# Hybrid decoder step on one core: samples' shift and scale rows in a home of their own, late masks in their own events, the samples' output product in column groups, broadcast rows over four units

## Chip, cores and metric

One Trainium2 chip, one core. The metric is the device time of one launch in microseconds (us).

## What is computed

One layer (DEPTH 1) for two groups that share weights: a prompt of 512 positions and 8 running samples of one position each, D_MODEL 1024.

```python
def layer(x, c, ...):
    mod = silu(c) @ w_mod + b_mod
    sh1, sc1, g1, sh2, sc2, g2 = split(mod, 6)
    m, st = token_mixers(modulate(x, sh1, sc1), ...)   # 8 gated-delta heads, 8 forgetting-attention heads, then @ w_out
    x = x + g1[:, None, :] * m
    x = x + g2[:, None, :] * peer(modulate(x, sh2, sc2), ...)
    return x, st

def gated_delta_chunked(q, k, v, g, beta, s0):   # in chunks: a triangular system of each head
    A = where(strict, bc[..., :, None] * einsum('nbhcd,nbhed->nbhce', kc, kc) * decay, 0.0)
    sol = triangular_solve(A, rhs, lower=True, unit_diagonal=True)

def peer(h, wq, subkeys, pu, pv):                # 8 heads, the best 16 of 128 x 128 experts each
    q = (xb @ wq).reshape(blk, 8, 2, 128)
    s = einsum('thpc,hpnc->thpn', q, subkeys)
    sv, si = top_k(s, 16)                        # of each half, then of the 16 x 16 sums
    act = gelu(einsum('thkd,td->thk', pu[eidx], xb)) * gate
    return einsum('thk,khd->td', act, pv[eidx])
```

`modulate(x, shift, scale)` is the RMS norm of x times (1 + scale) plus shift; the scale and shift rows are one row for the prompt and one row for each sample.

## The kernel before

All arithmetic is float32. The prompt's 512 positions are four tiles of 128. The first 600 us hold the modulation rows, the input projections, the convolution, attention, the samples' delta rule and the delta rule of tile 0. From then on the kernel is one long loop over **events**.

**The expert loop.** A unit is one tile and one of 8 heads; it has 16 events, one for each chosen expert of every position. There are 32 units, and after unit 27 a short unit of 8 events for the samples: 520 events. In each event POOL issues `gather(g)` (L2431): 128 rows of `peer_uv` of 8 KB each, 1 MiB, into one of eight buffers `UV`. Before it issues gather g it waits until PE has used the rows of g - 8 (`v_used`). DVE does `dot(e)` (L2191), the 1024 products and sum of 128 rows; then one step of the `picks` of the unit two ahead (L2092 to L2165: max, max_index, match_replace, one-hot compare, product, sum), and then the slot of the event before. ScalarE does `gelu` for two events at once, after the second one's dot (L1380, L1387), and makes the scaled diagonals (L1370). PE multiplies the value half of the rows by the diagonal, two events behind: in the first three tiles `value_pair` for two events at once with a stationary of 64 columns, later `value_step`.

**Slots.** Everything else that tiles 1 to 3 need is an ordered list that is laid over the events, one slot to an event: `delta_slots()` (L423) for the delta rule, then `post_slots(tile)` for the output projection (`wo`), norm and turns, query projection (`wq`) and scores. All four engines and SP's queue walk the same list; ScalarE and DVE take the slot of event e - 1 in event e. `("rest", 6)` is an empty slot. In tile 3 the eight samples ride along: their `wo` slots share the event of tile 3's. The weight matrices stream through two buffers `W` of 2 MiB.

**Delta rule of a late tile.** For each half hb of the heads: `decay` (exponents on DVE, exp on ScalarE), `product` (PE: two products of 4 x 128x128; DVE `decayed`, L1934, multiplies both by the decay matrix), and `mask(i, hb, lv)` (L1945): the matrix masked for level lv of the blockwise inversion, two buffers `M0`, `M1`. The solve of level lv reads mask lv. Masks 0 and 1 are made in the `product` slot, mask lv + 2 in the `solve` slot of lv. In the solve slot of level 0 DVE also does `first_level` (L1951, L1954).

**Output projection.** `mix_part(t, c, w, ks)` (L879) adds the products of two of eight k blocks for one half c of the 1024 columns. The samples' rows are the eight columns `HT[:, k, 512:520]`, used as a stationary of 8 columns with 512 moving ones. `mix_out(t, c)` (L2030) on DVE waits for the last of them, multiplies PSUM by the gate row g1 and adds to x; after c = 1 it sums the squares. `norm_second` (L2026) then applies norm, scale `SC2` and shift `SH2`. For the samples, `SH2[0:8]` and `SC2[0:8]` are overwritten with their own rows, after the norm of tile 3 has used the prompt's; SP loads them in the slot `("rest", 2)`.

**Broadcast rows.** The samples' unit needs each sample's h row on all 128 partitions: `sample_row(t, half)`, a matmul with a one-hot stationary (8 rows, 512 columns) and a ScalarE copy into `H2B`, 16 in all, one in every second event of units 24 and 25 (`rows_at`).

Of the kernel before, what the change touches and what calls it, by code (L numbers as in the profile page):

```python
# [13 lines left out]
P = 128  # L14
# [41 lines left out]
def hybrid_decoder_step(nc, a, o):  # L56

    ctx = ExitStack()
    with ctx:
# [170 lines left out]
        GATS = part(R1, 12216, 64, t=4, n=16)  # L230
        H2B = part(R2, 0, 8192, n=NB, d=D_MODEL)
        def h2_rows(t):
            return H2[t % 2] if t < TILES else HS2[0:NB, :]
# [189 lines left out]
        def delta_slots():  # L423

            slots = [("tokens", 0), ("tokens", 1), ("pairs", 0), ("pairs", 1)]
            slots += [(kind, hb) for kind in ("decay", "product") for hb in range(2)] + [("rest", 6)] * 3
            for lv in range(7):
                slots += [("solve", lv, hb) for hb in range(2)]
                slots += [(name, lv, hb) for hb in range(2) for name in ("X", "Y") if 0 < lv < 6 or lv and name == "Y"]
                slots += [("rest", 6)] if lv == 0 else []  # L430
            slots += [("wt",), ("rest", 6), ("vn",), ("rest", 6), ("o",), ("dS",), ("out", 0), ("out", 1), ("out", 2), ("out", 3), ("rest", 6), ("oT",)]
            return slots
# [39 lines left out]
        def rows_at(e):  # L472

            n, s_ = step_at(e)
            x = (n - 24) * 8 + s_ // 2 if n in (24, 25) and s_ % 2 == 0 else None
            return [divmod(x, 2)] if x is not None else []
# [5 lines left out]
        def _(pe):  # L482
# [396 lines left out]
            def mix_part(t, c, w, ks, last=None):  # L879
# [8 lines left out]
                last = last or (last is None and t > 0 and ks[-1] == KT - 1)  # L888
                b = banks[job_of[job][0]]
                for k in ks:  # L890
                    end = last and k == ks[-1]
# [208 lines left out]
        def _(act):  # L1100
# [303 lines left out]
            gates(0)  # L1404

            def post_slot(i, kind, c=0, j=0, q=0):

                if kind == "rest" and c in (0, 1):
                    if c == 0:
# [54 lines left out]
        def _(dve):  # L1464
# [561 lines left out]
            def norm_second(name, t):  # L2026
                n = P if t < 4 else NB
                norm_apply(nth_norm(name), x1_rows(t), h2_rows(t), SH2[0:n], SC2[0:n], squares_of(t, n))

            def mix_out(t, c):  # L2030
# [3 lines left out]
                if c == 0:  # L2034
# [4 lines left out]
                    if t == 4:  # L2039
                        dve.wait_ge(S("g1_in"), 32)  # L2040
                b = full_bank(dve, ("wo", c, t))
                tmp, x = h2_rows(t)[:, cs], x1_rows(t)[:, cs]
                V.tensor_tensor(tmp, b[0:n, :], g1[0:n, cs], ALU.mult).then_inc(free(("wo", c, t)), 1)
                job_read(dve, ("wo", c, t))
                step(V.tensor_tensor(x, x, tmp, ALU.add))
# [213 lines left out]
            def post_slot(i, kind, c=0, j=0, q=0):  # L2259
# [13 lines left out]
                elif kind == "product":  # L2273
                    decayed(i, c)
                    mask(i, c, 0)
                    mask(i, c, 1)
                elif kind == "solve" and c < 5:
# [165 lines left out]
        def _(sp):  # L2443
# [250 lines left out]
            def post_slot(i, kind, c=0, j=0, q=0):  # L2694
# [11 lines left out]
                elif kind == "oT":  # L2706
# [3 lines left out]
                    else:  # L2710
                        load(G1S[0:NB], mod_d[1:9, 2 * D_MODEL:3 * D_MODEL], "g1_in")
                        tile_in(4)
                        sp.wait_ge(S("state"), 9)
                        for r_ in range(2):
                            store(o["delta_prompt"][0, 0].rearrange("(j a) d e -> a d j e", a=2)[r_], ST[r_ * HD:r_ * HD + HD, :, r_ * HD:r_ * HD + HD], "results_out")
                elif kind == "rest" and c == 2 and i == TILES - 1:
                    sp.wait_ge(S("h_ready"), nth_h2(3) + 1)
                    for x, dst in enumerate((SH2, SC2)):
                        load(dst[0:NB], mod_d[1:9, (3 + x) * D_MODEL:(4 + x) * D_MODEL], "mv2_in")
                elif kind == "turn" and c == 4 and j == 0:  # L2720
# [62 lines left out]
```

## Time and profile before

| | |
|---|---|
| median of the runs | 2068.96 us (3 runs, 2068.7 to 2069.58) |
| the profiled execution | 2057.48 us, span of the profile 2055.6 us |
| PE busy | 1652.5 us, 80% of the span |
| DVE busy | 1345.8 us, 65% |
| POOL busy | 813.5 us, 40% |
| ScalarE busy | 667.4 us, 32% |
| moved by DMA | 729.19 MB, mean 355 GB/s; the gathers 545.82 MB of it |
| DMA share, 610 to 2034 us | 1.01 of the 16 DMA engines |

The busy shares are means over stages that differ. In the expert loop what counts is where the DMA share falls, and which engine stood still just before. Times of rows are microseconds from the span's start. PE counts two records to a float32 matmul.

### The profile page before, as it was taken

Reading aid. Unit: us, or ns where it says so; the run is one execution under the profiler, and the core shown is the slowest. Engines: PE = TensorE matmul, PEld = TensorE weight load, DVE = VectorE, ACT = ScalarE, POOL = GpSimd, SP = SyncE. Lnnn points to the kernel's source line nnn. Section 1 sums busy time; section 2 is a strip of 40 time slices with the busy share of each in tenths; the row PEclk is TensorE's granted clock in tenths of the full one; section 3 lists DMA queues with packets and bytes.
Section 4 is the critical chain, followed back from the end, with each engine's and each line's share of the span. In section 5 each row is a group of like instructions: output and inputs, shape, how many; then the busy total and the mean of one; then the engine's idle time right before and its main releaser. Section 6 shows DMA issues by size and latency. Waiting matters only on the chain.

```text
span 2055.6 us, 25881 instructions
## 1 busy us (share of the span) xinstructions
PE 1652.5 (80%) x8176; PEld 868.3 (42%) x8176; DVE 1345.8 (65%) x3086; ACT 667.4 (32%) x1955; POOL 813.5 (40%) x604
## 2 busy tenths in 40 slices
PE   6999988887978996776799677669978778977776
PEld 4546446554655552343355234325523442322232
DVE  4245766564468876656887665688757668676754
ACT  2111222211134452323355232335523333432332
POOL 0188673123014452434454233434424334444341
PEclk9999999888989997888799889889988999999999
DMA  8378644887689999999999999999999999999996
GB/s 300 110 265 284 216 159 154 306 278 227 221 311 414 404 416 412 414 415 422 377 406 421 413 413 415 421 397 401 421 389 362 416 419 416 421 422 422 421 409 280
DMA packets 168824, 729.19 MB, mean 355 GB/s; under 512 B 17621, under 2 KB 18470, under 8 KB 101986
## 3 DMA queue, kind: packets, MB, share of 16 engines
q0 software_dynamic: 75024, 545.82, 64.5%
q1 hardware_dynamic: 93666, 181.73, 25.6%
q8 instruction: 66, 1.08, 0.2%
q14 instruction: 68, 0.56, 0.1%
HBM read 718.50 MB, written 9.09 MB: 354 GB/s over the span
## 4 chain that ended last, share of the span: by engine, by line
PE 42%; DMA 30%; DVE 13%; issue 5%; SPq 4%; ACT 4%; POOL 1%; DVEq 0%; POOLq 0%; ACTq 0%
PE bank L484 41%; DMA R<-in_peer_uv,R 17%; DMA RING<-in_peer_uv,R 5%; DMA R<-in_w_out 5%; DVE RING L2191 3%; SPq L2445 3%; DVE R L2191 2%; DMA R<-in_peer_wq 2%; SPq L2504 2%; ACT R L1370 1%; PE bank L491 1%; POOL R L2431 1%; DMA RING<-in_w_mod 1%; DVE R L1945 1%; DMA R<-in_cache_v 1%
## 5 line engine op out<-in xcount | busy, mean ns | idle before, releaser
L2431 POOL DMA_INDIRECT RING<-in_peer_uv,R x390 | 441.3, 1131 | 693.6 <-PE bank L484 571.4
L484 PE MATMUL bank<-RING,R 128*64 128x512 f32 (+2 forms) x1560 | 519.0, 672 | 209.9 <-ACT R L1370 201.7
L2191 DVE SCALAR_TENSOR_TENSOR RING<-RING,MV 128x1024 f32<-128x1024 f32 x288 | 351.2, 1222 | 175.0 <-DMA RING<-in_peer_uv,R 165.5
L484 PE MATMUL bank<-R 128*128 128x128 f32 (+5 forms) x2184 | 391.8, 377 | 82.5 <-ACT R L1370 72.4
L484 PEld LDWEIGHTS bank<-RING,R 128*64 128x64 f32 (+2 forms) x1560 | 157.2, 160 | 472.8 <-issue 460.5
L484 PEld LDWEIGHTS bank<-R 128*128 128x128 f32 (+2 forms) x2184 | 253.0, 183 | 244.1 <-issue 235.5
L1380 ACT ACTIVATE R<-R 128x2 f32<-128x2 f32 x256 | 51.8, 202 | 715.7 <-DVE RING L2191 575.6
L2431 POOL DMA_INDIRECT R<-in_peer_uv,R x130 | 150.5, 1157 | 218.2 <-PE bank L484 200.9
L2191 DVE SCALAR_TENSOR_TENSOR R<-R,MV 128x1024 f32<-128x1024 f32 x96 | 117.4, 1223 | 58.3 <-DMA R<-in_peer_uv,R 56.6
L2191 DVE SCALAR_TENSOR_TENSOR RING<-RING,R 128x1024 f32<-128x1024 f32 x96 | 117.3, 1222 | 51.6 <-DMA RING<-in_peer_uv,R 46.3
L484 PEld LDWEIGHTS bank<-HT,R 128*128 128x128 f32 x1024 | 125.7, 199 | 56.2 <-issue 56.2
L484 PE MATMUL bank<-HT,RING 128*128 128x512 f32 x320 | 141.0, 598 | 0.0
L484 PE MATMUL bank<-HT,R 128*128 128x128 f32 (+1 forms) x1024 | 136.8, 289 | 2.9 <-DMA R<-in_peer_wq 2.8
L2355 POOL TENSOR_TENSOR MV<-MV,RING 128x2048 f32<-128x2048 f32 x22 | 99.3, 4525 | 86.7 <-DMA RING<-samp_d 55.3
L484 PE MATMUL bank<-R,HT 128*128 128x64 f32 (+4 forms) x320 | 108.2, 477 | 25.5 <-DMA R<-in_w_out 25.5
L1387 ACT ACTIVATE R<-R 128x1 f32<-128x1 f32 x512 | 122.8, 286 | 8.4
L484 PE MATMUL bank<-RING,HT 128*8 128x128 f32 (+5 forms) x768 | 108.6, 347 | 5.4 <-ACT HT L1120 3.7
L1370 ACT ACTIVATE R<-hide_q,R 128x64 f32<-128x64 f32 x384 | 110.0, 333 | 0.0
L484 PE MATMUL bank<-R,ident 128*128 128x512 f32 (+3 forms) x228 | 99.3, 537 | 0.1
L484 PEld LDWEIGHTS bank<-HT,RING 128*128 128x128 f32 x320 | 60.4, 192 | 72.0 <-issue 72.0
L484 PEld LDWEIGHTS bank<-R,HT 128*128 128x128 f32 (+1 forms) x320 | 51.1, 207 | 83.3 <-issue 75.5
L484 PEld LDWEIGHTS bank<-RING,HT 128*8 128x8 f32 (+1 forms) x768 | 64.8, 141 | 46.2 <-issue 44.6
(332 smaller groups left out, 1821.1 us busy)
## 6 DMA issues: line engine op xcount, KB each, us to landing
R<-in_peer_wq SPq DMA_DIRECT2D x16, 2048.0 KB
RING<-in_w_mod SPq DMA_DIRECT2D x12, 2048.0 KB, 8.0
MV<-in_cache_k SPq DMA_DIRECT2D x88, 256.0 KB, 3.7
R<-in_cache_v SPq DMA_DIRECT2D x84, 256.0 KB, 3.7
R<-in_w_out SPq DMA_DIRECT2D x6, 2048.0 KB
MV<-in_cache_v SPq DMA_DIRECT2D x44, 256.0 KB, 3.7
RING<-in_w_in SPq DMA_DIRECT2D x5, 2048.0 KB, 10.1
R<-in_cache_k SPq DMA_DIRECT2D x40, 256.0 KB, 3.5
```

Source lines behind the costliest of these rows:

```text
L484: i = nc.tensor.matmul(out, lhsT, rhs, start=start, stop=stop, **k)
L491: i = nc.tensor.transpose(out, in_, ident[0:n, 0:n])
L1370: A(dst[:, k % 4, :], ones_, ACT.Copy, scale=AG[:, n % 4, s_:s_ + 1]).then_inc(S("diagonal"), 1)
L1380: A(AG[:, n % 4, s_:s_ + 2], DOT[:, n % 4, s_:s_ + 2], ACT.Gelu).then_inc(S("gelu"), 1)
L1387: A(AG[:, n % 4, x:x + 1], AG[:, n % 4, x:x + 1], ACT.Copy, scale=gate).then_inc(S("weights"), 1)
L1945: V.tensor_tensor(M, AT, level[:, lv:lv + 1, :].to_broadcast([P, 4, P]), ALU.mult).then_inc(S(f"level{hb}"), 1)
L2191: V.scalar_tensor_tensor(u, u, 1.0, H2HIGH if s_ % 2 and n < PAIRED * PH else H2[n // PH % 2], ALU.mult, ALU.mult, accum_out=DOT[:, n % 4, ...
L2355: T(k, k, QB[:, n // 4 % 2:n // 4 % 2 + 1, :].to_broadcast([P, 4, 512]), ALU.mult).then_inc(S("kprod"), 1)
L2431: nc.gpsimd.indirect_dma_start(UV[g % UN], None, a["peer_uv"][0], bass.IndirectOffsetOnAxis(ap=idx, axis=0)).then_inc(S(f"uv_in{g % UN}"), 16)
L2445: sp.dma_start(dst, src, **k).then_inc(S(sem), 16)
L2504: return [sp.value_load(PTB[0:1, 4 * n + g:4 * n + g + 1], min_val=0, max_val=a["cache_k"].shape[1] - 1) for g in range(4)]
```

## The change

Four edits. (1) The delta slots of a late tile: `product` of a half does only the decay products, and the masks of levels 0 and 1 have a slot each behind it; the three rests after the products go, a rest comes between the two solves of level 0, so a tile has 62 slots of this kind instead of 60, and all that follows is two events later. (2) The samples' shift and scale rows get a place in `HT` (columns of tiles 0 and 1, which are free by then) and are loaded in the slot `oT` of tile 3. (3) The samples' part of `mix_part` becomes four matmuls of 128 columns for each k, whose outputs lie in the four groups of 32 partitions of the bank; ScalarE copies the four blocks to `HS2` (`sample_mix`), and DVE multiplies from there. (4) `rows_at` spreads the 16 broadcast rows over units 24 to 27, one in every fourth event.

```diff
+        SH2S, SC2S = HT[0:NB, :, 0:P], HT[0:NB, :, P:2 * P]
...
-            slots += [(kind, hb) for kind in ("decay", "product") for hb in range(2)] + [("rest", 6)] * 3
+            slots += [("decay", 0), ("decay", 1)]
+            slots += [s_ for hb in range(2) for s_ in (("product", hb), ("mask", 0, hb), ("mask", 1, hb))]
             for lv in range(7):
-                slots += [("solve", lv, hb) for hb in range(2)]
+                slots += [("solve", lv, 0), ("rest", 6), ("solve", lv, 1)] if lv == 0 else [("solve", lv, hb) for hb in range(2)]
...
-            x = (n - 24) * 8 + s_ // 2 if n in (24, 25) and s_ % 2 == 0 else None
+            x = (n - 24) * 4 + s_ // 4 if n in (24, 25, 26, 27) and s_ % 4 == 1 else None
...
+                if t == 4:
+                    for k in ks:
+                        for g in range(4):
+                            mm(b[32 * g:32 * g + NB, 0:P], HT[:, k, SEQ:TOK], w[:, k, g * P:(g + 1) * P], k == 0, k == KT - 1,
+                               full(job) if k == KT - 1 and g == 3 else None)
+                    return
...
+            def sample_mix(c):
+                b = full_bank(act, ("wo", c, 4))
+                for g in range(4):
+                    at = c * 512 + g * P
+                    A(HS2[0:NB, at:at + P], b[32 * g:32 * g + NB, 0:P], ACT.Copy).then_inc(S("sample_mix"), 1)
+                act.wait_ge(S("sample_mix"), 4 * c + 4)
+                act.sem_inc(free(("wo", c, 4)), 1)
...
-                norm_apply(nth_norm(name), x1_rows(t), h2_rows(t), SH2[0:n], SC2[0:n], squares_of(t, n))
+                x, h, sh, sc = x1_rows(t), h2_rows(t), SH2[0:n], SC2[0:n]
+                if t == 4:
+                    x, h, sh, sc = x.rearrange("p (k c) -> p k c", k=KT), h.rearrange("p (k c) -> p k c", k=KT), SH2S, SC2S
+                norm_apply(nth_norm(name), x, h, sh, sc, squares_of(t, n))
...
-                b = full_bank(dve, ("wo", c, t))
...
-                V.tensor_tensor(tmp, b[0:n, :], g1[0:n, cs], ALU.mult).then_inc(free(("wo", c, t)), 1)
-                job_read(dve, ("wo", c, t))
+                if t == 4:
+                    job_read(dve, ("wo", c, t))
+                    step(V.tensor_tensor(tmp, tmp, g1[0:n, cs], ALU.mult))
+                    settle()
+                else:
+                    b = full_bank(dve, ("wo", c, t))
+                    V.tensor_tensor(tmp, b[0:n, :], g1[0:n, cs], ALU.mult).then_inc(free(("wo", c, t)), 1)
+                    job_read(dve, ("wo", c, t))
...
                 elif kind == "product":
                     decayed(i, c)
-                    mask(i, c, 0)
-                    mask(i, c, 1)
+                elif kind == "mask":
+                    mask(i, j, c)
...
                         tile_in(4)
+                        for x, dst in enumerate((SH2S, SC2S)):
+                            load(dst, mod_d[1:9, (3 + x) * D_MODEL:(4 + x) * D_MODEL].rearrange("b (k c) -> b k c", k=KT), "mv2_in")
                         sp.wait_ge(S("state"), 9)
...
-                elif kind == "rest" and c == 2 and i == TILES - 1:
-                    sp.wait_ge(S("h_ready"), nth_h2(3) + 1)
-                    for x, dst in enumerate((SH2, SC2)):
-                        load(dst[0:NB], mod_d[1:9, (3 + x) * D_MODEL:(4 + x) * D_MODEL], "mv2_in")
```

## Rows read from the trace of the kernel before

**Rows 1.** The page: DMA share in tenths, 40 slices of 51.4 us.

```profile
DMA  8378644887689999999999999999999999999996
```

**Rows 2.** Windows: busy us per engine (x instructions), granted clock, DMA share, GB/s.

```profile
610.00:2034.00 1424.00, 1116.37 (x4677) 533.84 (x4678) 1008.40 (x2476) 539.91 (x1679) 584.13 (x512) 0.91 1.01 411
1020.00:1030.00 10.00, 8.19 (x36) 3.92 (x34) 6.65 (x17) 2.95 (x11) 3.75 (x4) 0.78 0.72 276
1160.00:1170.00 10.00, 10.00 (x23) 3.79 (x22) 2.74 (x11) 0.00 (x0) 1.87 (x2) 0.79 1.01 402
1380.00:1390.00 10.00, 7.97 (x32) 3.53 (x32) 7.24 (x14) 2.32 (x10) 2.73 (x3) 0.69 0.74 293
1530.00:1540.00 10.00, 10.00 (x26) 2.39 (x24) 1.39 (x2) 0.00 (x0) 1.87 (x2) 1.00 0.96 346
1540.00:1550.00 10.00, 10.00 (x29) 2.73 (x30) 7.92 (x18) 2.32 (x10) 4.06 (x2) 1.00 0.94 344
1550.00:1560.00 10.00, 10.00 (x28) 2.54 (x26) 2.97 (x5) 0.00 (x0) 1.87 (x2) 1.00 0.83 300
1570.00:1580.00 10.00, 7.99 (x30) 2.85 (x28) 9.63 (x21) 3.58 (x13) 4.92 (x4) 0.64 0.93 327
1710.00:1780.00 70.00, 67.63 (x144) 23.49 (x144) 56.99 (x161) 31.47 (x95) 35.94 (x29) 1.00 1.01 419
```

**Rows 3.** Timeline, DVE: start, us, line, operation, count, [idle before, releaser].

```profile
1372.51 1.29 DVE L1945 TENSOR_TENSOR R<-R,level 128x512 f32<-128x512 f32 x2 [0.17 <-DVE R L1934]
1373.72 1.22 DVE L2191 SCALAR_TENSOR_TENSOR RING<-RING,R 128x1024 f32<-128x1024 f32 x1
...
1376.73 1.29 DVE L1934 TENSOR_TENSOR R<-bank,R 128x512 f32<-128x512 f32 x2 [0.22 <-DVE R L2157]
1378.20 1.29 DVE L1945 TENSOR_TENSOR R<-R,level 128x512 f32<-128x512 f32 x2 [0.18 <-DVE R L1934]
1379.41 1.22 DVE L2191 SCALAR_TENSOR_TENSOR RING<-RING,MV 128x1024 f32<-128x1024 f32 x1
...
1387.05 0.69 DVE L1951 TENSOR_TENSOR R<-ident,bank 128x512 f32<-128x512 f32 x1 [2.58 <-PE bank L484]
1387.66 0.68 DVE L1954 TENSOR_TENSOR R<-ident,R 128x512 f32<-128x512 f32 x1
1388.52 0.69 DVE L1945 TENSOR_TENSOR R<-R,level 128x512 f32<-128x512 f32 x1 [0.18 <-DVE R L1954]
```

**Rows 4.** Timeline, ScalarE: the GELU of that pair of events.

```profile
1380.67 0.20 ACT L1380 ACTIVATE R<-R 128x2 f32<-128x2 f32 x1 [8.10 <-DVE RING L2191]
```

**Rows 5.** Timeline, POOL: gathers around the hole at 1380.

```profile
1376.47 0.94 POOL L2431 DMA_INDIRECT R<-in_peer_uv,R  x1 [6.95 <-PE bank L484]
1377.71 0.94 POOL L2431 DMA_INDIRECT R<-in_peer_uv,R  x1 [0.30 <-issue]
1385.92 0.94 POOL L2431 DMA_INDIRECT RING<-in_peer_uv,R  x1 [7.27 <-PE bank L484]
```

**Rows 6.** Timeline, PE: the value product that ends the wait.

```profile
1382.01 3.68 PE L484 MATMUL bank<-RING,R 128*64 128x512 f32 x8 [5.79 <-ACT R L1370]
```

**Rows 7.** Groups of PE by form, 1482 to 1600 us (tile 3's projection).

```profile
L484 PE MATMUL bank<-RING,R 128*64 128x512 f32 x112 | 34.3, 742 | 11.4 <-ACT R L1370 11.4
L484 PE MATMUL bank<-R,HT 128*128 128x512 f32 x32 | 17.6, 678 | 5.2 <-DMA R<-in_w_out 5.2
L484 PE MATMUL bank<-R,HT 128*8 128x512 f32 x32 | 16.0, 624 | 0.0
```

**Rows 8.** Groups of PE by form, 75 to 300 us (input projections).

```profile
L484 PE MATMUL bank<-RING,HT 128*8 128x128 f32 x448 | 13.3, 273 | 0.5 <-ACT HT L1120 0.5
```

**Rows 9.** Timeline, DVE: the samples' product with the gate row, their norm.

```profile
1540.21 0.68 DVE L2043 TENSOR_TENSOR R<-bank,R 8x512 f32<-8x512 f32 x1 [0.37 <-PE bank L484]
...
1575.94 0.08 DVE L2191 DVE_READ_ACCUMULATOR RING<-RING,R 128x1 f32 x1
```

**Rows 10.** Timeline, ScalarE: score copies of tile 3 and samples.

```profile
1608.20 0.57 ACT L1341 ACTIVATE R<-bank 128x512 f32<-128x512 f32 x1
1608.67 0.57 ACT L1344 ACTIVATE R<-bank 8x512 f32<-8x512 f32 x1
```

**Rows 11.** Timeline, DVE: first step of the picks on those scores.

```profile
1623.17 0.48 DVE L2092 MAX8 R<-R 128x8 f32<-128x128 f32 x2
```

**Rows 12.** Groups of PE by form, 1700 to 1800 us: broadcast rows.

```profile
L484 PE MATMUL bank<-R,ident 8*128 8x512 f32 x32 | 19.3, 683 | 0.0
```

**Rows 13.** Timeline, SP's queue: loads from mod_d.

```profile
1569.07 9.86 SPq L2445 DMA_DIRECT2D R<-mod_d  x3
```

More of the change, by code:

```diff
@@ L1404, in _ @@
             gates(0)
+            def sample_mix(c):
[5 more added lines that the diff above has]
+                act.sem_inc(free(("wo", c, 4)), 1)
             def post_slot(i, kind, c=0, j=0, q=0):
-                if kind == "rest" and c in (0, 1):
+                if kind == "wo" and j == 4 and q == 3:
+                    sample_mix(c)
+                elif kind == "rest" and c in (0, 1):
                     if c == 0:
```

## The prediction

> **What bounds the kernel now.** I read the page's DMA row first [rows 1]: from the thirteenth slice to the last but one the 16 DMA engines are at nine tenths or more. That is the expert loop of 520 events, and the reader is to see that no engine's busy share is the point there: transfers are. The windows say it with two digits [rows 2]: from 610 to 2034 us the DMA share is 1.01, and a stretch in which nothing is missing, as 1160 or 1710 to 1780, reads the same (packets overlap, so "full" is a little over 1). So the loop lasts as long as its bytes take, plus the holes in which nothing is in flight. The second thing to see in [rows 2] are those holes, each as (1.01 minus share) x 10 us: 2.9 us at 1020, 2.7 us at 1380, and 0.5, 0.7 and 1.8 us at 1530, 1540 and 1550, then 0.8 us at 1570. These are all that this change can reach; a saving anywhere else in the loop is spent waiting for the next gathered megabyte.
>
> Then I asked what makes a hole, with the timelines of 1370 to 1390. POOL issues a gather when PE has used the rows eight events earlier (v_used), and here it stands still for 6.95 and 7.27 us [rows 5], against some 2.5 us of transfer per gather: 1 MiB at 420 GB/s. It waits for PE, and PE waits 5.79 us for ScalarE's scaled diagonal [rows 6], ScalarE 8.10 us for the second dot product of its pair [rows 4], and that dot is late because DVE is full [rows 3]: between the dot at 1373.72 and the next at 1379.41 lie the end of a pick, two products (1.29 us), two masks (1.29 us) and before the first of them the other half's two masks. So the chain is DVE, ACT, PE, POOL, DMA. The hole at 1020 is the same place one tile earlier.
>
> The holes from 1530 to 1560 are another thing: PE is busy for 10.00 of 10 us in all three [rows 2]. It is the output projection of tile 3, which has the eight sample rows with it; tile 2 does the same without samples from 1160, and there the share is 1.01 [rows 2].
>
> **Masks in their own events.** Nothing is removed: four masks of 0.69 us a tile remain on DVE. What moves: the event of product 0 loses two masks (1.29 us with their overlap), the next event loses product 1 and its two masks (from 1376.73 to 1379.41, and 0.22 us of wait before) and gets one mask. The dot of 1379.41 therefore starts 1.29 + 2.9 - 0.69 = 3.5 us earlier, at about 1375.9, and with it ACT, the pair of value products on PE and the gather that was issued at 1385.92 [rows 3 to 6]. The hole begins when the gathers issued at 1376.47 and 1377.71 are through, and it is 2.7 us wide, so 3.5 us cover it. What is late next: product 1 now comes two events later, and the first solve of each half one to two events later, with a rest between the halves instead of three before them. A solve of level 0 costs DVE three passes of 0.69 us [rows 3] beside a dot of 1.22 us, 3.3 us in an event of some 2.5 us, and a rest behind it pays that back. I take 2.5 us of the hole of tile 2 and 2.4 of tile 3: **4.9 us**. Bounds: 0 (the hole comes back at the solves) and 5.6 (both whole). Tile 1 has no hole of that size, so I count nothing there.
>
> **Samples' product in column groups.** Before, 16 matmuls of 8 columns by 512 take 16.0 us (32 records, two to a float32 matmul) [rows 7]. After, each becomes four of 128 columns in four column groups. The trace has just this form in the input projections: 448 records, seven jobs of 32 matmuls, in 13.3 us, or 1.9 us a job [rows 8]. Two jobs are 3.8 us, so PE loses 12.2 us of work, some 3 us in each pair of events. A pair of events had 2.4 us of value product (34.3 / 14, those at a lower clock among them), 4.4 us of tile 3 (17.6 / 4) and 4.0 of samples, 10.8 us; now it has 7.8, against 5 us of gathers and the two weight chunks of 2 MiB, 5 us each, that are loaded inside the stage. Over the eight events that is 31 us of PE for 20 + 10 us of transfers: even. Tile 2, with 27 us, has no hole. I take 2.8 of the 3.0 us.
>
> Added: four ScalarE copies of 8x128 for each half. A copy of 8x512 took 0.57 us [rows 10], so one is at most that and four at most 2.3 us; they are hidden in part behind the mix of tile 3's own 128 rows, which DVE does first (twice 0.69 us, and 1.2 us of squares in the second half). DVE's product is then from SBUF instead of PSUM, and I take the same 0.68 us [rows 9]. DVE was waiting for PE there anyway, and after the change PE is done 3 to 12 us earlier. Cost: 0, at most 2 us for both halves if the cover is gone.
>
> The Trainium skill speaks of this edit in its page TensorEngine Tiling (Array Packing), Performance Considerations: tiling makes TensorE faster but not the emptying of PSUM. By that rule the four copies would be the new limit; by the row of 0.57 us they are 2.3 us against 6 us of PE work saved in a half, and the sum stays.
>
> **Shift and scale rows in a home of their own.** Two loads of 32 KB move from behind the norm of tile 3 to the `oT` slot, past the wait for that norm, ahead of the delta_prompt store, and off the G2S load. DVE did not wait for them before: the norm of the samples, at 1575.94, begins with no idle time before it [rows 9]. SP spent 9.86 us issuing three such loads while the ring was full [rows 13]; 6.6 us more behind the `oT` slot end before the first half of the projection is done and SP has to issue the next weights. Saved 0, cost 0 (bounds: -0.4, if the samples' turn comes earlier, to +1). I let the 0.8 us hole at 1570, the norms of this stage after a backlog, shrink by half: **0.4 us**, since the backlog is smaller.
>
> **Broadcast rows over four units.** Sixteen matmuls of 1.2 us each (19.3 us) [rows 12] with their ScalarE copies now come one in four events instead of one in two. PE was full from 1710 to 1780, but the DMA share was 1.01 [rows 2]: no hole, no gain. In the two new units PE gets 1.2 us more in four events, 10 us, and in the old ones it carried twice that. Cost 0 (bounds -0.3 to +0.5).
>
> **Two events later.** Two slots more before everything that follows in a tile. The picks of the next tile need its scores: ScalarE copied them at 1608.20 [rows 10] and DVE began the picks at 1623.17 [rows 11]. Two events are 5 to 6.5 us of these 15. Cost 0.
>
> **Sum.** 4.9 + 2.8 + 0.4 = 8.1 us. The profiled execution took 2057.48 us for a span of 2055.6: it would take 2049.4. The shown runs have a median of 2068.96, 11.5 us above, which I read as slower transfers; the same holes give 2068.96 - 8.1 = **2060.9 us**, 0.4% faster.
>
> **Rivals.**
> *A, the holes of the masks return at the solves.* DVE's work is the same, and the matmuls after 1390 keep PE full. For it: a solve's event stays at 3.3 us of DVE for 2.5 of transfer. Against: the first solve now has a rest behind each half. Gain only 3.2 us: 2065.8. Chance 0.12.
> *B, the column groups give nothing.* Each part goes from full width to quarter width and back, 32 changes; at one 512-column matmul of 1.1 us for every second change, 16 x 1.1 us eat the 12.2. For it: none of these parts stood between full-width ones before. Against: the value products are half-width (128*64) between full-width ones and show no idle time but that for ScalarE [rows 7]. Gain 4.9 us: 2064.1. Chance 0.10. The Trainium skill has this as a rule, in the same page under Tiling Modes, Key Properties: a change of the tiling mode drains TensorE.
> *C, nothing to measure.* On a chip whose transfers are slower the holes may be shorter than in this profile: 11.5 us over 1424 us is 0.8%, 0.2 us in the 25 us before each. That alone leaves the gain; but if the edits only move the holes, 2069. Chance 0.12.
> *D, slower.* The two events delay the scores so that the picks wait in DVE, in front of the dots, in each of three tiles. It decides only from a delay of 15 us [rows 10, 11]; two events are 5 to 6.5. With 4 us a tile and no gain: 2068.96 + 12 = 2081; with the gain, 2073. Chance 0.06.
> The forecast has 0.60.
>
> **Range and chances.** The forecast's own range is 2058.5 (all named holes closed, 9.4 us, and a little of tile 1) to 2064 (half of each). A and B reach to 2066; C and D are left out: 2057.5 to 2067. A change under 0.2%, 4.1 us, can't be told from none: faster 0.60 + 0.09 of B and 0.04 of A; same most of A and C, 0.20; slower D and a little, 0.07.
>
> **What would show it.** Right: DMA share 1.01 at the two product stages; no POOL wait over 5 us there; the samples' matmuls as 128 records of 128 columns in about 4 us; share over 0.99 through tile 3's projection; the loop's last gather landing 8 us earlier. Wrong: a hole of 2 us or more after the first solves (A); idle PE between sample parts (B); a wait before DVE's first pick of a unit (D).

## The result, and the profile after

The changed kernel took 2053.4 us (median of 5 runs, 2049.55 to 2059.03) beside 2068.95 us for the kernel before (5 runs, 2067.09 to 2069.58): ratio 0.9927, 95% interval 0.9902 to 0.9952. Two later comparisons, with 5 rounds each, gave 0.9923 (0.9906 to 0.9941) and 0.9945 (0.9929 to 0.9961). The mean of the three is 0.9932, or 14 us of 2068. The forecast was 8.1 us and 2060.9. It came out as forecast in its direction and at two places (the step on DVE, the samples' matmuls), and wrong in size: the range ended at 2057.5, and all three medians of the changed kernel (2053.4, 2052.79, 2055.96) lie below it.

The windows of the changed kernel (columns as in [rows 2]); its whole loop first, then the product stages of tiles 2 and 3, then the projections:

```profile
612.00:2036.00 1424.00, 1091.41 (x4774) 532.97 (x4775) 1010.91 (x2479) 540.70 (x1686) 586.32 (x512) 0.92 1.01 411
...
1020.00:1030.00 10.00, 7.71 (x34) 3.84 (x32) 8.28 (x18) 5.29 (x14) 5.51 (x5) 0.83 0.99 379
...
1190.00:1200.00 10.00, 10.00 (x22) 3.62 (x22) 0.00 (x0) 0.00 (x0) 1.87 (x2) 0.78 0.67 240
...
1380.00:1390.00 10.00, 7.15 (x32) 3.02 (x30) 9.52 (x22) 2.32 (x10) 5.76 (x4) 0.84 1.01 420
1540.00:1550.00 10.00, 10.00 (x75) 3.63 (x74) 2.00 (x3) 1.07 (x4) 1.87 (x2) 1.00 1.07 310
1550.00:1560.00 10.00, 10.00 (x71) 3.81 (x70) 7.97 (x21) 2.32 (x10) 5.96 (x4) 1.00 1.03 406
1570.00:1580.00 10.00, 7.39 (x19) 2.08 (x16) 9.55 (x20) 4.58 (x14) 3.76 (x2) 0.50 1.03 408
```

The hole of [rows 2] at 1380 is closed (420 GB/s for 293), the one at 1020 mostly (379 for 276; 418 and 413 in the two later profiled executions, e5 and e17), and in the projection 1550 reads 406 for 300. But the last column also shows what the forecast passed over. At 1540 the share is 1.07 and only 310 GB/s are moved. In [rows 2], too, the shares 0.96 and 0.94 stand beside 346 and 344 GB/s, where a full stretch has 419. The share says whether an engine has something in flight, the last column what arrives.

One hole is new, at 1190. It stands in tile 2's projection, which none of the edits touches except by its time. PE, in the timeline of the same execution, waited for the second chunk of `w_out`:

```profile
1189.51 6.10 PE L486 MATMUL bank<-R,HT 128*128 128x512 f32 x8 [9.66 <-DMA R<-in_w_out]
```

The next two profiled executions of the same kernel don't have it (414 and 416 GB/s at 1190).

The product stage of tile 3, DVE timeline, answers to [rows 3]:

```profile
1377.18 1.28 DVE L1953 TENSOR_TENSOR R<-bank,R 128x512 f32<-128x512 f32 x2
1378.64 1.23 DVE L2218 SCALAR_TENSOR_TENSOR RING<-RING,R 128x1024 f32<-128x1024 f32 x1 [0.18 <-DVE R L1953]
...
1381.58 0.69 DVE L1964 TENSOR_TENSOR R<-R,level 128x512 f32<-128x512 f32 x1
1382.19 1.22 DVE L2218 SCALAR_TENSOR_TENSOR RING<-RING,MV 128x1024 f32<-128x1024 f32 x1
1383.33 0.08 DVE L2218 DVE_READ_ACCUMULATOR RING<-RING,MV 128x1 f32 x1
1383.33 0.69 DVE L1964 TENSOR_TENSOR R<-R,level 128x512 f32<-128x512 f32 x1
```

The reader is to see one mask (0.69 us, L1964) between two dots. In [rows 3] the second half's two products and two masks stand between the dots of 1373.72 and 1379.41, and the first half's two masks just before them. From the end of product 0 (0.18 us before the dot of 1378.64) to the start of the second dot it is 3.7 us. In [rows 3] it is 7.1 us (1379.41 less 1372.34, which is 0.17 us before the masks). So the step is 3.3 us, forecast 3.5. ScalarE's wait for the second dot of the pair falls from 8.10 us [rows 4] to 4.76, as its timeline shows:

```profile
1383.45 0.20 ACT L1388 ACTIVATE R<-R 128x2 f32<-128x2 f32 x1 [4.76 <-DVE RING L2218]
```

And POOL's timeline, answering to [rows 5]:

```profile
1382.64 1.58 POOL L2458 DMA_INDIRECT R<-in_peer_uv,R  x1 [6.99 <-PE bank L486]
1384.52 1.45 POOL L2458 DMA_INDIRECT R<-in_peer_uv,R  x1 [0.30 <-issue]
1386.96 1.62 POOL L2458 DMA_INDIRECT RING<-in_peer_uv,R  x1 [0.99 <-PE bank L486]
```

POOL still waits 6.99 us once. The forecast had named the absence of any wait over 5 us as a sign that it was right, and that sign did not come. The hole is gone all the same: before, two such waits followed each other (the gathers of 1376.47 and 1385.92, [rows 5]) and made the hole; one by itself is covered by the gathers already in flight (420 GB/s at 1380).

PE by form in the projection, 1480 to 1605 us, answers to [rows 7]:

```profile
L486 PE MATMUL bank<-RING,R 128*64 128x512 f32 x122 | 34.4, 687 | 16.2 <-ACT R L1378 16.0 <-issue 0.2
L486 PE MATMUL bank<-R,HT 128*128 128x512 f32 x32 | 18.2, 698 | 7.4 <-DMA R<-in_w_out 7.4
...
L486 PE MATMUL bank<-R,HT 128*8 128x128 f32 x128 | 5.4, 291 | 0.0
```

The samples' part is 128 records in 5.4 us with no idle time in front of it, for 16.0 us [rows 7]; forecast 3.8. Mean length times count is 37 us, so the records overlap nearly seven deep. In [rows 8], the same form in the input projections, it is nine (448 of 273 ns in 13.3 us). Why they overlap so deeply is not shown. ScalarE's four copies stand as one row in its timeline:

```profile
1547.89 1.15 ACT L1419 ACTIVATE R<-bank 8x128 f32<-8x128 f32 x4 [13.54 <-PE bank L486]
```

They take 1.15 us, not 2.3. The Trainium skill's rule (TensorEngine Tiling (Array Packing), Performance Considerations) that emptying PSUM gains nothing from tiling is borne out in kind (four copies of 8x128 take 1.15 us where one of 8x512 took 0.57 [rows 10]) and has no weight here: 2.3 us of copies in the whole stage against 10.6 us less of PE. The copies did not become the limit.

### The profile page after: what moved, and what is told of

Its sections match the earlier page's. It is cut to its first block, busy times and chain, and to the rows that moved or that the text cites. A ratio compares the mean times of both kernels' runs of the same rounds, so it can differ in the third digit from the quotient of the medians.

```text
span 2057.2 us, 26082 instructions
## 1 busy us (share of the span) xinstructions
PE 1627.0 (79%) x8272; PEld 866.1 (42%) x8272; DVE 1353.0 (66%) x3086; ACT 668.3 (32%) x1962; POOL 815.4 (40%) x604
## 4 chain that ended last, share of the span: by engine, by line
PE 38%; DMA 29%; DVE 15%; issue 6%; ACT 4%; SPq 4%; POOL 2%; another core or an unknown queue 0%; DVEq 0%; POOLq 0%; ACTq 0%
PE bank L486 37%; DMA R<-in_peer_uv,R 13%; DMA RING<-in_peer_uv,R 11%; DMA R<-in_w_out 4%; DVE RING L2218 4%; SPq L2472 3%; DVE R L2218 2%; ACT R L1378 1%; PE bank L493 1%; SPq L2531 1%; POOL MV L2382 1%; DMA R<-in_cache_v 1%; DMA RING<-in_w_mod 1%; DVE R L1964 1%; ACT R L1388 1%
## 5 line engine op out<-in xcount | busy, mean ns | idle before, releaser
L486 PE MATMUL bank<-RING,R 128*64 128x512 f32 (+2 forms) x1560 | 508.2, 658 | 212.5 <-ACT R L1378 202.6
L486 PE MATMUL bank<-R 128*128 128x128 f32 (+6 forms) x2184 | 395.0, 376 | 89.9 <-ACT R L1378 78.3
L2218 DVE SCALAR_TENSOR_TENSOR RING<-RING,MV 128x1024 f32<-128x1024 f32 x288 | 351.7, 1223 | 172.7 <-DMA RING<-in_peer_uv,R 162.5
L486 PEld LDWEIGHTS bank<-R 128*128 128x128 f32 (+3 forms) x2184 | 257.4, 185 | 256.7 <-issue 248.9
L486 PE MATMUL bank<-R,HT 128*128 128x64 f32 (+5 forms) x416 | 95.2, 401 | 34.6 <-DMA R<-in_w_out 34.6
```

Source lines behind the costliest of these rows:

```text
L486: i = nc.tensor.matmul(out, lhsT, rhs, start=start, stop=stop, **k)
L2218: V.scalar_tensor_tensor(u, u, 1.0, H2HIGH if s_ % 2 and n < PAIRED * PH else H2[n // PH % 2], ALU.mult, ALU.mult, accum_out=DOT[:, n % 4, ...
```

## Experiments

Each comparison has 5 rounds beside the kernel before on the same chip. Two yardsticks are used. The first is the ratio of times, whose interval is about 0.0017 to either side (3.5 us). The second is the length of the loop in the profiled execution, from the start of DVE's dot of event 0 to that of the last of the 512 dots of the prompt's tiles. The two timeline rows that bound it, first for the kernel before in e1, then for the changed kernel in e5:

```profile
617.93 1.23 DVE L2191 SCALAR_TENSOR_TENSOR RING<-RING,R 128x1024 f32<-128x1024 f32 x1 [0.22 <-DVE R L2204]
...
2051.73 1.23 DVE L2191 SCALAR_TENSOR_TENSOR R<-R,MV 128x1024 f32<-128x1024 f32 x1 [1.22 <-DMA R<-in_peer_uv,R]
```

```profile
615.87 1.23 DVE L2218 SCALAR_TENSOR_TENSOR RING<-RING,R 128x1024 f32<-128x1024 f32 x1 [0.22 <-DVE R L2231]
...
2037.14 1.23 DVE L2218 SCALAR_TENSOR_TENSOR R<-R,MV 128x1024 f32<-128x1024 f32 x1 [1.23 <-DMA R<-in_peer_uv,R]
```

That is 1433.8 us against 1421.3. What lies ahead of the loop differs between executions whatever the kernel (event 0 at 609.8 to 619.9 us), and the loop leaves that out. But it is one execution: among executions of one kernel the loop differs by 3 us (before) to 8 us (after). So the loop is also cut up by events. Events 0 to 128 hold the slots of tile 1, 128 to 256 those of tile 2, 256 to 320 the delta rule of tile 3, and 320 to 384 tile 3's projection, norm and scores; this last stretch repeats within 1.2 us wherever a kernel was profiled more than once. The rest of the loop takes 340.8 to 342.1 us in every kernel. All results, stretches and loop in us:

| | ratio | 0 to 128 | 128 to 256 | 256 to 320 | 320 to 384 | loop |
|---|---|---|---|---|---|---|
| before | 1 | 359.9, 360.6 | 363.7, 364.0 | 166.4, 168.0 | 199.9, 199.5 | 1430.6, and e1 1433.8 |
| e1 before again | 0.9991 (0.9975 to 1.0007) | 360.6 | 364.0 | 168.0 | 199.5 | 1433.8 |
| e2 masks only | 0.9973 (0.9958 to 0.9987) | 357.0 | 361.3 | 164.3 | 203.1 | 1427.0 |
| e3 columns only | 0.9994 (0.9975 to 1.0013) | 361.6 | 364.5 | 167.5 | 194.9 | 1430.1 |
| e4 rows only | 1.0004 (0.9988 to 1.002) | 360.4 | 364.1 | 166.5 | 199.2 | 1431.6 |
| e12 home only | 0.9991 (0.9977 to 1.0005) | 360.5 | 363.3 | 168.5 | 200.2 | 1434.2 |
| after, e5, e17: all four | 0.9927, 0.9923, 0.9945 | 358.1, 357.1, 356.9 | 368.6, 362.1, 363.1 | 165.4, 164.4, 163.4 | 195.8, 196.5, 196.7 | 1429.3, 1421.3, 1421.5 |
| e6, e18: without home | 0.9958, 0.9959 | 357.3, 357.1 | 363.1, 362.3 | 164.7, 162.5 | 199.1, 200.3 | 1425.4, 1423.2 |
| e7 without columns | 0.9983 (0.9966 to 1.0001) | 356.6 | 362.9 | 164.1 | 202.9 | 1428.5 |
| e8 without masks | 0.9966 (0.9951 to 0.9981) | 360.6 | 365.4 | 166.5 | 193.3 | 1428.0 |
| e9 two rests more | 0.9997 (0.9979 to 1.0014) | 358.0 | 364.2 | 166.0 | 205.0 | 1434.4 |
| e10 all four, no rests at the solves | 0.9948 (0.9927 to 0.9968) | 361.1 | 365.1 | 167.0 | 197.9 | 1432.1 |
| e11 home loaded late | 0.9959 (0.9939 to 0.9978) | 357.0 | 363.7 | 165.1 | 207.4 | 1434.4 |
| e13 store late | 0.996 (0.9944 to 0.9977) | 357.0 | 362.5 | 164.9 | 196.4 | 1422.1 |
| e14 home before the weights | 0.9946 (0.9929 to 0.9963) | 357.2 | 363.0 | 165.3 | 200.5 | 1427.5 |
| e15 both | 0.9969 (0.9953 to 0.9984) | 357.2 | 362.8 | 166.4 | 201.0 | 1428.7 |
| e16 rows as before | 0.9958 (0.9938 to 0.9979) | 357.4 | 361.1 | 164.3 | 196.6 | 1421.1 |

### One part at a time (e1 to e4, e12)

e1 is the kernel before, unchanged.

> The kernel before, unchanged, for its trace on the chip of these runs. The profile before took 2057.5 us where the timed executions took 2069. If the 11.5 us are slower transfers, the loop of this trace has the same holes (13 us in all) and a lower rate; if they are holes that one execution had and another had not, the trace shows a wide hole somewhere else. Ratio to before: 1.000, both theories.

It took 2069.07 us, the same as the kernel before. Its span was 2066.9 for the 2055.6 of the profile shown ahead of the prediction, but its loop was only 3.2 us longer; 8.2 us lay ahead of event 0 (617.93 for 609.77). The forecast's "slower transfers" were mostly not in the loop, as far as these two executions show.

e2 makes only the edit of the delta slots (and is two events later):

```diff
-            slots += [(kind, hb) for kind in ("decay", "product") for hb in range(2)] + [("rest", 6)] * 3
+            slots += [("decay", 0), ("decay", 1)]
+            slots += [s_ for hb in range(2) for s_ in (("product", hb), ("mask", 0, hb), ("mask", 1, hb))]
...
-                slots += [("solve", lv, hb) for hb in range(2)]
+                slots += [("solve", lv, 0), ("rest", 6), ("solve", lv, 1)] if lv == 0 else [("solve", lv, hb) for hb in range(2)]
...
```

> Only the masks in events of their own (two more events a tile). Forecast's theory: 4.9 us less than before, the holes at the two product stages gone. Rival A: no gain. A third theory, that the measured 15.6 us come from where the later slots stand against the weight loads: 8 us or more.

5.6 us faster by the ratio, 5.2 by the loop (mean of before 1432.2). The windows of e2:

```profile
690.00:700.00 10.00, 10.00 (x55) 5.64 (x53) 8.32 (x23) 5.65 (x19) 4.89 (x4) 1.00 1.00 406
1020.00:1030.00 10.00, 6.72 (x37) 3.06 (x34) 9.63 (x24) 5.10 (x14) 5.90 (x6) 1.00 1.00 408
1380.00:1390.00 10.00, 7.64 (x32) 3.03 (x28) 8.01 (x19) 4.82 (x14) 5.38 (x5) 0.83 1.01 419
1580.00:1590.00 10.00, 8.33 (x42) 3.40 (x39) 8.28 (x24) 6.22 (x18) 6.84 (x5) 0.86 0.73 278
```

Both known holes are closed: events 128 to 256 took 2.6 us less than the mean of before and 256 to 320 took 2.9 less. Tile 1 gives as much as either: events 0 to 128 took 357.0 us for 359.9 and 360.6. The kernel before has a hole there too, which the share hardly shows, in its windows:

```profile
680.00:690.00 10.00, 10.00 (x54) 6.04 (x54) 8.81 (x22) 4.65 (x15) 5.69 (x4) 1.00 0.96 359
690.00:700.00 10.00, 9.67 (x56) 5.57 (x54) 7.39 (x17) 4.31 (x14) 4.95 (x4) 1.00 0.99 397
```

Shares of 0.96 and 0.99 make 0.7 us; bytes make 2.0. Against that, a hole at 1580 is new, and events 320 to 384 took 3.4 us more.

e3 makes only the column groups:

```diff
+                if t == 4:
+                    for k in ks:
+                        for g in range(4):
+                            mm(b[32 * g:32 * g + NB, 0:P], HT[:, k, SEQ:TOK], w[:, k, g * P:(g + 1) * P], ...)
+                    return
```

> Only the samples' output product in column groups with its four ScalarE copies. Forecast's theory: 3.2 us less than before, the samples' matmuls of tile 3 in about 4 us instead of 16. Rival B: no gain, idle PE between the parts. If the term was mis-sized: 6 to 10 us less.

The stage is 4.8 us shorter, but the ratio moved by only 1.2 us and the loop by 2.1. The DVE timeline, POOL's timeline and the window of e3 show what came back:

```profile
1582.78 0.15 DVE L1542 RECIPROCAL small<-small 8x1 f32<-8x1 f32 x1 [4.97 <-DMA R<-mod_d]
```

```profile
1591.91 1.53 POOL L2453 DMA_INDIRECT RING<-in_peer_uv,R  x1 [9.54 <-PE bank L484]
```

```profile
1590.00:1600.00 10.00, 10.00 (x48) 5.25 (x45) 8.91 (x28) 6.10 (x18) 4.78 (x5) 0.81 0.67 242
```

With its product done earlier, the samples' norm comes before its shift and scale rows: DVE waits 4.97 us for them, and a hole of 4 us follows (242 of 420 GB/s). Before, the norm began with no wait [rows 9].

e4 has only the rows' line (`n in (24, 25, 26, 27) and s_ % 4 == 1`).

> Only the 16 broadcast rows over units 24 to 27. Forecast's theory: no change within 0.2%. If PE, full from 1710 to 1780, is the bound there in the slower executions that the runs show and the profile before did not: 3 to 8 us less.

No difference. e12 has only the home: the two loads in slot `oT` into `HT`, and the norm reading from there.

> The kernel before with the home alone. The forecast costed it at nothing, and in the trace before DVE does not wait for these rows: 1.000. If SP's queue or the weight chunks behind it gain by it: 2 us or more less than before.

No difference in time, and the loop not shorter. The four parts alone add up to 5.6 + 1.2 - 0.8 + 1.9 = 7.9 us, which is near the forecast's 8.1 (by the loops 5.9); the whole is 14 (by the loops of e5 and e17 10.8). Each part carries some 3 us of uncertainty, the sum some 6, so the times alone do not show that the parts help each other. The stretches of the traces do, below, in one place.

### One part left out (e5 to e8, e17, e18)

e5 and e17 are the changed kernel. e6 and e18 leave out the home, e7 the column groups, e8 the mask slots; e6 and e18:

```diff
-                        for x, dst in enumerate((SH2S, SC2S)):
-                            load(dst, mod_d[1:9, (3 + x) * D_MODEL:(4 + x) * D_MODEL].rearrange("b (k c) -> b k c", k=KT), "mv2_in")
...
+                elif kind == "rest" and c == 2 and i == TILES - 1:
+                    sp.wait_ge(S("h_ready"), nth_h2(3) + 1)
+                    for x, dst in enumerate((SH2, SC2)):
+                        load(dst[0:NB], mod_d[1:9, (3 + x) * D_MODEL:(4 + x) * D_MODEL], "mv2_in")
```

> The changed kernel, unchanged, timed over more executions than the first five. The forecast was 8.1 us less than before (0.4%); the first comparison gave 15.1 us less (0.73%, interval 0.48 to 0.98%). The parts alone gave 5.6, 1.2 and -0.8 us. If the first number is right, 0.9927 comes back and the parts work together; if it was a favourable draw of executions that differ by 10 us among themselves, 0.995 to 0.997.

> All but the home of the samples' shift and scale rows. The trace with the column groups alone has DVE waiting 4.97 us for these rows, and a hole of 3.2 us behind it. Theory from that trace: the wait comes back here, 3 us slower than all four. The forecast's term: no difference.

> All but the column groups. Forecast's term with what the home adds: 3 to 4 us slower than all four; tile 3's projection has its holes of 3 us again. If the column groups are worth nothing: no difference.

> All but the masks' own events (10 slots before the first X again, nothing two events later). Forecast's term: 4.9 us slower than all four, with the holes at the product stages of tiles 2 and 3 back. If the masks carry the surplus of the first comparison: 8 to 12 us slower.

> The changed kernel once more. e13 to e16 had no kernel with all four edits beside them on their chip. Theory P (the parts of the change really lean on each other, home and columns above all): ratio 0.992 to 0.993 again. Theory Q (part of the 0.9923 was the chip and the hour; the comparisons differ by 0.2% between calls): 0.994 to 0.9955, which is what e13 to e16 gave.

> All four edits but the home, a second time. Theory P: 0.9955 to 0.996, some 7 us above all four beside it, and a wait of DVE on R<-mod_d of 5 us or more. Theory Q: the wait is there, but the difference to all four beside it is 2 to 4 us.

Without the home 7.2 us are missing in the one comparison and 2.9 in the other (4.1 and 1.7 by the loop); that is theory Q of e17 and e18, by which the wait is there and the difference small. The wait for the rows is there both times, 7.63 us in e6 and 9.73 in e18, and in none of the kernels with home in slot `oT`. The DVE timeline and the window of e18, and its SP timeline:

```profile
1579.58 0.15 DVE L1543 RECIPROCAL small<-small 8x1 f32<-8x1 f32 x1 [9.73 <-DMA R<-mod_d]
```

```profile
1580.00:1590.00 10.00, 6.22 (x28) 3.13 (x30) 9.82 (x29) 5.45 (x16) 1.16 (x2) 0.60 0.48 197
```

```profile
1564.90 17.68 SPq L2468 DMA_DIRECT2D R<-mod_d  x3
```

SP takes 17.68 us to issue the three small loads, behind two `wq` chunks of 2 MiB; in e5 one such load with nothing before it takes 0.30 us.

By ratios: masks alone (e2) 5.6 us; columns, home and rows together (e8) 7.0 us; sum 12.6, against the 11.4 to 15.9 of the whole. Those two groups add up within the intervals. Inside the second, columns and home lean on each other, as the column 320 to 384 of the table shows: without the columns the home changes the stretch by +0.5 us (e12) and -0.2 (e7 against e2), with them by -1.6 (e8 against e3) and -2.6 to -3.6 (e5 and e17 against e6 and e18).

### The masks' rival and the two events (e9, e10)

e9 is the kernel before with five rests behind the products instead of three: the shift by two events, nothing else. e10 is the changed kernel without either rest at the first solves. The second of these rests the kernel before has too, so e10 takes away more than the change had added:

```diff
-                slots += [("solve", lv, 0), ("rest", 6), ("solve", lv, 1)] if lv == 0 else [("solve", lv, hb) for hb in range(2)]
+                slots += [("solve", lv, hb) for hb in range(2)]
-                slots += [("rest", 6)] if lv == 0 else []
```

> The kernel before with five rests instead of three after the products: every later slot two events later, the masks where they were. If the masks' gain (5.6 us alone, 8 in company) is their own: 1.000, and the holes at both product stages stay. If it comes from where the later slots stand against the unit's picks and the weight loads: 3 to 6 us less than before.

> All four edits, but without the two rests around the first solves, so that a tile keeps the 60 slots of before. If only the spreading of the masks counts: the same as all four (0.992). If the rests pay back what the first solves cost (forecast's reason against rival A): 2 to 4 us slower than all four, with a hole after the first solves.

e9: no gain in time, 2.3 us gained in tile 1 and 1.2 in events 256 to 320 (where the two executions of before differ by 1.6), 5.3 lost in events 320 to 384. The two events are not free there; their 0 is a balance. The gain in tile 1 also means that part of what e2 won there can come from the later start alone. e10's windows:

```profile
680.00:690.00 10.00, 9.14 (x34) 4.20 (x36) 9.90 (x25) 4.62 (x17) 2.48 (x2) 0.72 0.91 353
1020.00:1030.00 10.00, 7.74 (x38) 4.32 (x38) 8.46 (x19) 4.03 (x16) 6.39 (x6) 0.84 0.90 330
1040.00:1050.00 10.00, 10.00 (x41) 4.67 (x38) 9.63 (x25) 3.40 (x12) 3.11 (x3) 0.80 0.82 310
```

The hole at 1020 is smaller and a second stands 20 us behind it, at the solves: rival A, as it would have been without the rests. By stretches e10 gains nothing on the kernel before in any of the three that hold the delta rule (361.1, 365.1 and 167.0 for 360.3, 363.8 and 167.2 on average). So the masks' own slots pay only together with the rests. By time e10 is 3.3 us behind the mean of all four (0.9948 for 0.9932); the loop of its profiled execution says 10.7 us, and how much the rests are worth between these two stays open.

### Where the small loads stand in SP's queue (e11, e13, e14, e15)

e11 moves the home's loads from `oT` to the slot of the second rest, with no wait for the norm. e13 issues the delta_prompt store at the loop's end, e14 the home's loads one slot ahead of `w_out`'s first chunk, e15 both.

```diff
+                elif kind == "rest" and c == 2 and i == TILES - 1:      # e11
+                    for x, dst in enumerate((SH2S, SC2S)):
+                        load(dst, mod_d[1:9, ...], "mv2_in")
```

```diff
+                    if i == TILES - 1:                                  # e14
+                        for x, dst in enumerate((SH2S, SC2S)):
+                            load(dst, mod_d[1:9, ...], "mv2_in")
```

> All four, but the samples' shift and scale rows are loaded where they were before, in the slot after the projection, into their own place and with no wait for the norm of tile 3. If what made DVE wait (7.63 us in the trace without the home) is that SP waited for the norm: as fast as all four. If it is the two weight chunks queued ahead of them on SP's ring: most of the wait stays, 4 to 8 us slower than all four.

> The changed kernel with one edit: the store of delta_prompt, in pieces of 256 bytes, is issued by SP at the end of the expert loop instead of in the slot oT of tile 3, right behind the loads of the samples' rows. Theory S (the small pieces take transfer time in the projection of tile 3: there the DMA share read 1.14 at 258 GB/s): the stretch from 1540 to 1550 us carries over 350 GB/s and the kernel is 1.5 to 2.5 us faster than with all four edits, ratio to the kernel before about 0.991. Theory N (the stage is bound by PE and the two weight chunks): no change in the stage, ratio 0.9923 as with all four.

> The changed kernel with one edit: the samples' shift and scale rows are loaded in the slot just before the one that loads the first w_out chunk of tile 3, instead of in slot oT. Theory S (a small load costs only when it queues behind a 2 MiB chunk): with all four these loads had no wait, so ratio 0.9923, and DVE has no wait on HT<-mod_d. Theory N (the strided loads take transfer time themselves): they now fall into a stretch that is full, the stage gains 0.5 to 1 us, and the time is the same or 0.5 us less. A ratio above 0.9945 speaks against both.

> The edits of e13 and e14 together. Theory S: as e13, about 2 us faster than all four, ratio about 0.991. Theory N: ratio 0.9923.

e11 parts the two reasons that the home could have: the loads wait for no norm and are still late. Its SP and DVE timelines and the window:

```profile
1542.76 14.00 SPq L2472 DMA_DIRECT2D R<-in_peer_wq  x2
1556.80 5.64 SPq L2472 DMA_DIRECT2D HT<-mod_d  x2
```

```profile
1589.98 0.15 DVE L1544 RECIPROCAL small<-small 8x1 f32<-8x1 f32 x1 [16.56 <-DMA HT<-mod_d]
```

```profile
1590.00:1600.00 10.00, 5.82 (x26) 2.94 (x28) 9.83 (x29) 5.45 (x16) 0.94 (x1) 0.57 0.01 5
```

Two loads of 32 KB, issued from 1556.80 right behind a weight chunk, are waited for until 1589.98, and then the transfers stand still for 10 us. Place in the queue is what counts, and being too early costs as well: in e14 the same loads stand ahead of `w_out`, and PE, in its timeline, gets the chunk late (13.85 us for the 8.71 of e5):

```profile
1539.01 6.36 PE L486 MATMUL bank<-R,HT 128*128 128x512 f32 x40 [13.85 <-DMA R<-in_w_out]
```

Events 320 to 384 take 3.9 us longer than in e5 and e17, the loop 6. The time does not show it: 0.9946, and 0.9945 for e17, in other comparisons; this contradiction stays. Theory N of e14, a stage shorter by 0.5 to 1 us, fell; of theory S the part on DVE held, which does not wait for these rows in e14. In e15 PE waits 14.5 us for the chunk and the stage takes 201.0 us; both its theories (0.991 and 0.9923) missed the 0.9969.

e13 has the store of 256-byte pieces out of the stage. Its window:

```profile
1540.00:1550.00 10.00, 10.00 (x71) 3.77 (x71) 4.75 (x11) 1.90 (x8) 4.41 (x3) 1.00 1.01 312
```

The share falls from 1.07 to 1.01, the 310 GB/s stay at 312, and the stage stays at 196.4 us: theory S fell. (The ratio, 0.996, is above the 0.9923 that theory N named; no stretch of the trace shows why.) The Trainium skill (DMA: Bandwidth & Descriptors, Specifications) says that pieces under 512 bytes don't reach the line rate. The share's fall agrees with it, and the stage does not gain by their going. What takes the rest of the bytes at 1540 is open; no kernel here shows it.

### The rows in company (e16)

e16 is the changed kernel with `rows_at` as before.

> The changed kernel with the 16 broadcast rows again in units 24 and 25, one in every second event. The forecast's view (a stage whose DMA share is 1.01 has nothing to give): ratio 0.9923, as with all four. Rival (the parts help each other here too, as home and columns did): 1 to 3 us slower, ratio 0.993 to 0.9945, with a hole in the units 24 and 25 at 1710 to 1780 us.

The loop is 1421.1 us, as with all four, and the hole that the rival expected is not there: 1710 to 1780 us carries 420 GB/s. The ratio, 0.9958, lies 2.7 us above e17's with overlapping intervals; the rows are worth nothing that could be found. No version tried beats the changed kernel.

## Why the prediction was wrong in size, and what in it was right

**What bounds the kernel.** Right: the loop lasts as long as its bytes and its holes. The first step that failed is the sizing, "each as (1.01 minus share) x 10 us". By the last column of the same rows, (420 less GB/s) / 420 x 10 us, the three windows of the projection are 1.8, 1.8 and 2.9 us, not 0.5, 0.7 and 1.8, and 1570 is 2.2, not 0.8: 8.7 us for 3.8. The holes at 1020 and 1380 are 3.4 and 3.0 for 2.9 and 2.7. e8 says which yardstick is better: from 1530 to 1590 us the kernel before is short of 10.1 us by bytes and e8 of 3.1, and the stage is 6.4 us shorter. By shares the two are short of 4.0 and 0.

**Masks, 4.9 us.** "Tile 1 has no hole of that size, so I count nothing there" is the second step that failed: tile 1 gave 3.3 us in e2 and 3.2 in e5 and e17 (357.0 for 360.3). All twelve profiled executions with mask slots and rests have 356.6 to 358.1 there, the six with neither edit nor shift 359.9 to 361.6. Tile 3's 2.4 came out at 2.9 in e2 and 3.3 in e5 and e17 (events 256 to 320). Tile 2's 2.5 came out at 2.6 in e2, but at 1.2 on average of e5 and e17. The step on the dot, 3.5 us, measured 3.3. By time the masks are worth 5.6 us alone and 7.1 in company (14.1 less e8's 7.0). The argument against rival A, a rest behind each half, was right: without the rests (e10) there is no gain in these stretches.

**Columns, 2.8, and home, 0.4.** PE's part was right: 5.4 us for 16.0, and no idle time; rival B is refuted. That the stage would gain "2.8 of the 3.0 us" was short by the sizing above: events 320 to 384 fell by 4.8 us in e3 and 6.4 in e8. The third failed step is the home's "Saved 0, cost 0", read from a norm that did not wait, in the DVE timeline of the kernel before:

```profile
1575.94 0.15 DVE L1525 RECIPROCAL small<-small 8x1 f32<-8x1 f32 x1
```

It did not wait because the samples' product was late; once the columns had made it early, the rows were next, 5 to 10 us late (e3, e6, e18). The two parts act in series, and a sum over parts, each read from the trace of before, can't show that.

**Rows, 0; copies, 0.** Right (e4; 1.15 us of copies a half).

**Two events later, 0.** Right in sum (e9: 0.9997), and right that the picks would not wait: DVE's idle time before their first step is 7.8 us over the whole execution in the kernel before, in the changed one and in e9. So rival D is out. Wrong where it was not looked at: the projection lost 5.3 us in e9, 3.4 in e2 and 3.3 between e8 and the changed kernel. Why the later start lengthens tile 3's projection was not taken apart. PE waits 9.07 us for `w_out` in e2 and 7.6 in e9, for 5.21 and 5.85 in the kernel before; but e12, with no later start, has 7.4, so this is an argument and no test.

**From 2057.5 to 2069.** "Slower transfers" was wrong for 8.2 of the 11.5 us (e1): they lie ahead of the loop, where the change does nothing.

**Size.** By the traces the sum closes. e5 and e17 against the two executions of before gain 3.2 us in tile 1 (forecast 0), 1.2 in tile 2 (2.5), 3.3 in tile 3's delta rule (2.4) and 3.1 in its projection (2.8 + 0.4, but made of 6.4 won and 3.3 lost), together 10.8. That the last number is near its forecast is luck: two errors cancel. The first profiled execution of the changed kernel, with its hole at 1190, is left out here; with it the mean loop gains 8.2 us. By time it is 14 (11.4 to 15.9). Two kernels whose loops are as short as e5's, e13 and e16, came out at 0.996 and 0.9958, that is 8 to 9 us, which suggests that comparisons of equal loops differ by more than their intervals say. What of the 14 us is more than the traces' 10.8 stays open.

## What to carry to other kernels

Size a hole by the bytes that are missing in it, not by the share of time in which some transfer is in flight, and do so at every place that the edit touches, also where no hole stands out: here tile 1 gave as much as either of the tiles with a visible hole. Of every part that makes something earlier, ask what its consumer reads next and when that load was issued: a transfer that nobody waits for now is free only as long as something else is late. Here a small load behind large weight chunks in one queue arrived 33 us after its issue (e11), and with one in front PE waited 5 us longer for the chunk (e14), so its slot is a choice with two wrong sides.

## What the runs showed of the hardware

- Two loads of 32 KB, issued by SP right behind 2 MiB chunks, were there 33 us after the start of their issue (e11), and the issue of three of them took 17.68 us (e18).
- A DMA share over 1 can go with few bytes: 1.07 at 310 GB/s with a store in 256-byte pieces in the stage, 1.01 at 312 without it (e13).
- Matmuls of 8 columns in four column groups: 128 records of a mean 291 ns in 5.4 us, between full-width ones with no idle time.
- What lies ahead of the loop varied by 10 us between executions (609.8 to 619.9), and by 8.2 us between two of one kernel (before and e1).
- Windows of nearly the same share moved different amounts: 0.96 stands beside 346 GB/s (1530) and 359 GB/s (680) in the kernel before, 1.01 beside 419.
